# Every sixteenth slab loaded by two transfers, of 120 and of 8 rows

**Trace summary.** The page is one execution under the profiler, slowest core; times in us unless marked ns, Lnnn a source line. Parts: engine busy times, 40 slices in busy tenths (PEclk is TensorE's granted clock), DMA queues, the critical chain, the costliest instruction groups (busy, mean ns, idle before and its releaser), DMA issues.

```text
span 812.9 us, 8152 instructions; the slowest of 8 cores (807.2 to 812.9 us)
## 1 busy us (share of the span) xinstructions
PE 622.5 (77%) x3395; PEld 278.4 (34%) x3395; DVE 67.0 (8%) x180; ACT 85.8 (11%) x178; POOL 66.0 (8%) x177
## 2 busy tenths in 40 slices
PE   4898988899999987666766876766767766666664
PEld 3464333334443452143222221222222223333332
DVE  2514100000110000000000000000000000000000
ACT  2001112021222110000110000000000001000000
POOL 4000100030000000000011101111001110000000
PEclk9998999999999999999999999999999999999999
DMA  8999999999999999999999999999999999998997
GB/s 257 339 320 342 334 341 338 347 331 345 341 337 336 337 331 344 338 343 334 339 340 342 334 342 335 341 335 335 340 338 339 337 338 337 341 327 270 331 340 190
DMA packets 40210, 268.40 MB, mean 330 GB/s; under 512 B 5859, under 2 KB 6957, under 8 KB 8301
## 3 DMA queue, kind: packets, MB, share of 16 engines
q1 hardware_dynamic: 39098, 265.30, 97.1%
q0 software_dynamic: 736, 2.36, 0.8%
q10 hardware_dynamic: 340, 0.22, 0.1%
HBM read 267.20 MB, written 0.65 MB: 330 GB/s over the span
## 4 chain that ended last, share of the span: by engine, by line
DMA 69%; PE 28%; DVE 2%; issue 1%; ACT 0%; SPq 0%; DVEq 0%
DMA raw<-in_slabs 69%; PE ps L919 27%; PE ps L1176 0%; PE ps L1212 0%; DVE rstd_kv L704 0%; DVE rstd_x L704 0%; PE ps L1147 0%; ACT z_sb L493 0%; DVE c_t L765 0%; DVE norm_b L694 0%; DVE norm_a L694 0%; PE ps L1142 0%; DVE rstd_kv L694 0%; ACT norm_b L496 0%; ACT norm_a L496 0%
## 5 line engine op out<-in xcount | busy, mean ns | idle before, releaser
L919 PE MATMUL ps<-raw,h 128*42 128x512 f32 x704 | 173.2, 612 | 79.8 <-DMA raw<-in_slabs 76.2
L919 PE MATMUL ps<-raw,h_own 128*42 128x512 f32 (+1 forms) x512 | 119.0, 598 | 6.0 <-DMA raw<-in_slabs 5.2
L919 PE MATMUL ps<-raw,hid 128*42 128x256 f32 x704 | 84.7, 381 | 48.5 <-DMA raw<-in_slabs 48.0
L919 PEld LDWEIGHTS ps<-raw,h 128*42 128x42 f32 x704 | 44.3, 119 | 189.8 <-issue 150.0
L919 PEld LDWEIGHTS ps<-raw,hid 128*42 128x42 f32 x704 | 49.3, 118 | 82.8 <-issue 65.5
L493 ACT ACTIVATE z_sb<-ps,rstd_rows 106x512 f32<-106x512 f32 (+1 forms) x38 | 26.1, 687 | 320.3 <-PE ps L919 320.3
L919 PEld LDWEIGHTS ps<-both_groups,z_sb 106*128 106x128 f32 (+1 forms) x352 | 42.7, 191 | 30.5 <-issue 30.3
L919 PEld LDWEIGHTS ps<-raw,h_own 128*42 128x42 f32 (+1 forms) x512 | 29.3, 119 | 66.8 <-issue 63.9
L919 PE MATMUL ps<-both_groups,z_sb 106*128 106x42 f32 (+1 forms) x352 | 47.5, 285 | 0.0
L919 PE MATMUL ps<-h,raw 128*128 128x264 f32 (+1 forms) x160 | 39.4, 448 | 10.4 <-DMA raw<-in_slabs 10.4
L919 PE MATMUL ps<-raw,merged 128*42 128x256 f32 x256 | 30.9, 381 | 16.3 <-DMA raw<-in_slabs 16.3
(11 more groups left out here) (195 smaller groups left out, 323.8 us busy)
## 6 DMA issues: line engine op xcount, KB each, us to landing
raw<-in_slabs SPq DMA_DIRECT2D x248, 1024.0 KB, 33.0
xT<-in_x_all SPq DMA_DIRECT2D x4, 528.0 KB, 12.3
raw<-in_slabs SPq DMA_DIRECT2D x4, 256.0 KB, 8.3
raw<-in_slabs SPq DMA_DIRECT2D x1, 512.0 KB, 27.6
cst<-in_consts SPq DMA_DIRECT2D x1, 418.0 KB, 15.2
x<-in_x_tok SPq DMA_DIRECT2D x2, 168.0 KB
out_y<-x ACTq DMA_DIRECT2D x2, 84.0 KB
out_y<-x SPq DMA_DIRECT2D x2, 84.0 KB
```

Source lines behind the costliest of these rows:

```text
L919: return nc.tensor.matmul(out, lhs, rhs, start=start, stop=stop, skip_group_check=True)
```

**Timings so far.**

- time, median of 3 runs: 814.35 us (814.34 to 816.81)
- profiled execution: its time: 814.71 us
- profiled execution: span of the slowest core: 812.9 us
- spans of the 8 cores: 807.2 to 812.9 us
- TensorE busy: 622.5 us, 77%
- VectorE, ScalarE, GpSimd busy: 67.0, 85.8, 66.0 us
- moved by DMA: 268.40 MB, mean 330 GB/s
- chain that ended last: DMA 69%, TensorE 28%, VectorE 2%
- SyncE waiting for TensorE before a slab's transfer: 449.4 us, 213 times

**Computes.**

```python
h = rmsnorm(x, norm_attn_g)
z = h @ w_in                                   # 2048 x (3072 + 512 + 64 + 1024 + 4096)
q, c_kv, k_rope, u_pool, z_gate = jnp.split(z, SPLITS, axis=-1)
...
merged = gates[:, :, 0] * (o_attn @ w_attn_out) + gates[:, :, 1] * (o_pool @ w_pool_out)
x = x + merged @ w_o
z = rmsnorm(x, norm_ffn_g) @ w_up              # 2048 x 11264
hid = silu(conv(z[..., :D_FF])) * z[..., D_FF:]
x = x + hid @ w_down                           # 5632 x 2048
y = rmsnorm(x, norm_final_g)
```

**Modification.** A slab with g % 16 == 8 is loaded by two transfers on the same queue, of its rows 0 to 119 and of its rows 120 to 127, into the same buffer. Both count on the buffer's semaphore, and TensorE waits for a count that has one more step of 16 for each split slab that the buffer has held.

```diff
+        def rows_of(g):
+
+            return (slice(0, 120), slice(120, P)) if g % 16 == 8 else (slice(0, P),)
...
                 n = slab_columns(g)
-                sp.dma_start(raw[slot_of(g)][:, 0:n], slabs[g, :, 0:n]).then_inc(raw_full[slot_of(g)], 16)
+                for at in rows_of(g):
+                    sp.dma_start(raw[slot_of(g)][at, 0:n], slabs[g, at, 0:n]).then_inc(raw_full[slot_of(g)], 16)
...
                 if g != LAST:
-                    pe.wait_ge(raw_full[slot_of(g)], 16 * (g // RING + 1))
+                    pe.wait_ge(raw_full[slot_of(g)], 16 * sum(len(rows_of(b)) for b in range(g % RING, g + 1, RING)))
                 return raw[slot_of(g)]
```

**Effect.** Change in run time: +6.4%.

The kernel with the split slabs took 867.29 us (median of 5 runs, 864.86 to 870.70), the kernel before in the same comparison 815.47 us (814.34 to 817.26). The ratio is 1.0636, 95% interval 1.0599 to 1.0672: 6.4% slower, 52 us, or 3.2 us for each of the 16 split slabs. One whole slab takes about 3.1 us. The cause, as far as the runs show it: around a slab that is cut by rows the packets of all the core's DMA engines take longer, and the core moves about two thirds of what it usually does. Which rows of the buffer the pieces went to decided whether this happened.

The account below looks back on a forecast made before the run. The prediction took the slowest DMA engine's load to bound the kernel: 814.35 us, minus 6 for the laggard, plus 6.2 for the eight loaded engines, minus 3.1 for the spared engine's work, about 811.5 us, range 805.5 to 818.5.

Parts of the forecast that it names:

- faster at 0.46: Whole kernel: faster by over 0.3% had chance 0.46, within 0.3% 0.31, slower by over 0.3% 0.23.
- TensorE waits for slabs, so the end is set by the slowest engine's load: Whole kernel: TensorE waits 171.9 us in 142 waits on slab transfers; mid-kernel, sixteen always-busy DMA engines move 339 GB/s.
- What moves is the deal: Split slabs: bytes stay the same; 120 rows go to fifteen engines, eight each, 8 rows to eight engines, one each.
- Eight engines get 8 KB more for each split slab: Over 16 split slabs: eight engines get 16 x 8 KB more, adding 6.2 us each.
- One engine lags by about 6 us: At the change from twelve slabs ahead to four: mean engine leads the slowest; up to 6 us go if laggard is spared.
- The spared engine's 50 us: Over 16 split slabs: the last engine is spared 16 x 64 KB, about 50 us; 3.1 us of all sixteen, partly usable.
- Added issues are hidden: SyncE's queue: the added issues are hidden behind transfers that are 33 us in flight.
- The strongest way to the other side: Kernel end: laggard is another engine or changes, eight loaded engines set 820.5 us, or 818 partly shared; slower had 0.23.

**Why the prediction was wrong.**

The prediction was 811.5 us, range 805.5 to 818.5, and faster at 0.46. The time was 867.29 us against 815.47, a ratio of 1.0636. The main cause: the slab is cut by rows, and around each such slab, for some 11 us in the mean, the packets of all sixteen engines take about 570 ns where an undisturbed one takes 309. The kernel before was compared with kernels that cut the same 16 slabs otherwise. With two halves by columns, each of all 128 rows, the time was 815.97 us (ratio 1.0055); with two halves by rows, of the same bytes and an even load, 861.94 us (1.0572). That it is the place of the rows in the buffer was shown by two kernels that read the same 64 rows of fifteen slabs in pieces of 8 rows. Written to neighbouring rows, the median core had 21.5 slow pieces (2.5 us of the span in which the median 8 KB packet took 450 ns or more); written to rows four apart, 1.5. In time the two differed by only some 3.5 us, so the step from the slow stretches to the 52 us is in part argued.

Point by point:

- TensorE waits for slabs, so the end is set by the slowest engine's load. That the transfers set the end is right: the chain that ended last was DMA to 69% before and to 72% after. But the prediction read a load as bytes, and that was the fault below.
- What moves is the deal, 120 rows on fifteen engines and 8 rows on eight. The traces agree: the packets that count a landed share grew by 112 = 16 x (15 + 8 - 16).
- Eight engines get 8 KB more for each split slab, 6.2 us in all. This is the step that failed. It priced each row at the pace it has in a whole slab, 3.1 us for eight packets, and put the effect on all other packets at nothing. In fact all packets near a split slab got slower: in the slow stretch at the first one the core moved 206 to 229 GB/s in place of 328 to 354. One split slab alone, slab 8, had put the kernel 3.3 to 4.5 us back at slabs 9 to 16 (median of the cores, by the times at which the slabs land). In place of 6.2 us the cut cost 52 us. That the extra rows aren't the cause is shown by the kernel that loads rows 0 to 119 alone: with fifteen slabs without their 8-row piece it still lost 42 us (853.12 us, ratio 1.0512).
- One engine lags by about 6 us, which the cut would give back. There was indeed a laggard in the kernel before: at slab 217 of the slowest core the last engine counted its share 14.9 us after the first, 3.7 us after the last but one, and 8 to 9 us after the median engine. Over the eight cores the spread from first to last was 7.4 to 15.3 us there. Whether the laggard was the spared engine isn't shown. A gain of 6 us can't be told from a loss of 52 us.
- The spared engine's 50 us are 3.1 us of all sixteen, partly usable. What the others gained from it is not seen. There is a catching up, at 419 GB/s for 2.5 us after the first slow stretch, but it also comes with two halves by rows, where no engine is spared (395 GB/s over 5 us on the same core).
- Added issues are hidden. Nearly: in the column split the 16 additional transfers, together with packets of half the size, cost 4.5 us.
- The strongest way to the other side, with the eight loaded engines setting the end at 820.5 us, had the right sign and the wrong mechanism.
- The granted clock of TensorE was 0.938 of full speed after and 0.987 before on the slowest core, and TensorE was busy for 654.8 us in place of 622.5. The prediction had no such term, and it isn't the cause: the kernel before took 810.11 us in an execution with 0.946 to 0.958 on its eight cores. With the split by columns TensorE was busy for 644.5 us at 0.951 and the time was 815.97 us.

The Trainium skill, "SBUF — State Buffer", section "Door 1: The DMA port swizzle (why `[64,N]` ≈ `[32,N]`)", says that the bandwidth of a DMA depends on how many of sixteen ports its partitions reach. The Trainium skill, "DMA: Bandwidth & Descriptors", section "The descriptor swizzle", says that in a transfer of 128 partitions each engine writes one port, by a rule in the bits of the partition number, and that the rows of an engine aren't eight neighbours. The two kernels that differed only in the rows of the buffer agree: neighbouring rows gave slow stretches (21.5 pieces of 2.5 us), and rows four apart, by that section the rows of each engine's own port, none to speak of (1.5). With what I first made of it, all engines in step at one piece, the traces don't agree. Sixteen-row pieces, which reach four ports, should then have had packets of 4 x 309 = 1,236 ns and have cost 109 us. The worst 2.5 us at the first cut slab had a mean of 707 ns, and the cost was 34 us. The measurements decide.

A likely reading, argued and not shown, is that the engines are out of step (14.9 us from first to last before the change at slab 217), so at any moment some are at the cut slab and others at whole ones. Then an engine outside its own rows meets the engine that owns them wherever the cut is made, and 34 to 52 us come out of any cut. The traces don't tell which engine moved a packet, and no run tells such a clash from one among the engines of the cut slab itself. What stays open is why half a slab written by eight engines to neighbouring rows cost only 3.5 us. Part of it may be that cores make up lost time between slow stretches, and by very different amounts: in the changed kernel one core with 67 slow pieces ended 11 us later than before, another with 80 ended 56 us later. Open is also how much of the remaining difference, from 861.94 us with even halves to 867.29 us, is the uneven load: the intervals of the two ratios overlap.

**What to carry to other kernels.**

In a stream of tiles of 128 rows, load each by transfers that have all 128 rows, and if one must be cut, cut it by columns: sixteen such cuts cost 4.5 us here, by rows 34 to 52 us. A transfer of fewer rows slowed its neighbours as well, so its price wasn't that of its own bytes. When DMA engines are busy all the time and GB/s falls, look at the duration of one packet before counting bytes for each engine.

**What was not expected of the hardware.**

- In the whole-slab stream an 8 KB packet has a mean of 385 ns (median core) though some 64% of them take 312 ns or less. Right after the first slow stretch almost all took about 313 ns for some 5 us, and the core moved 419 and then 413 GB/s where it usually moves 340. So the usual rate isn't the limit of the sixteen engines.
- Finer pieces were not worse: eight of 16 rows cost 34 us, four of 32 rows 52 us, two of 64 rows 46 us.
- Leaving out half of fifteen slabs, 7.9 MB or 2.9% of the bytes, made the kernel only 1.2% faster with rows four apart. That the eight engines with the first 64 rows carry as much as before may be the reason; no run shows it.
- Slow stretches and lost time go together only loosely: two cores with 67 and 80 slow pieces ended 11 and 56 us later than before.
